# Causal attention of a two-layer mixer: head order of the value products, and mask and row maximum in one operation

### What does this kernel compute?

```python
def causal_block_attention(score_fn, v):
    ...
    def one_block(i):
        start = i * Q_BLOCK
        s = score_fn(start)
        qpos = start + jnp.arange(Q_BLOCK)
        s = jnp.where(kpos[None, :] <= qpos[:, None], s, -jnp.inf)
        p = jax.nn.softmax(s, axis=-1)
        return jnp.einsum('bhqk,bkhd->bqhd', p.astype(v.dtype), v)
```

### What does the change do?

Two things in the attention loop. In the value products the order of the loops is turned round: for each pair of heads, key block by key block, the head of the left half and the head of the right half follow each other; before, each head ran through its key blocks alone. In DVE's part the masking addition over two heads (diagonal columns only) and the reduction over two heads are replaced by one `tensor_tensor_reduce` per head, which adds the mask to all of the head's columns, writes them back and leaves the maximum; a small operation per bank then changes the sign of the two maxima. The mask of the older key block is a table of 128 zero columns (`clear`) ahead of `causal`, so the table that is loaded at the start grows from 773 to 901 columns.

```diff
-            ("freq1", 1), ("freq2", 1), ("causal", 128), ("iota", 128), ("eps", 1), ("row", 1)]
+            ("freq1", 1), ("freq2", 1), ("clear", 128), ("causal", 128), ("iota", 128), ("eps", 1), ("row", 1)]
...
-                for i in range(4):
-                    half, h = 64 * (i % 2), h0 + i
+                for pair in range(2):
                     for kb in range(qb + 1):
-                        mm = nc.tensor.matmul(k.bank[6 + u % 2][half:half + 64, (i // 2) * P:(i // 2) * P + P],
-                                              v[:, kb, h * HD:(h + 1) * HD], turned[u % 2][:, kb, i, :],
-                                              start=(kb == 0), stop=(kb == qb))
+                        for i in (2 * pair, 2 * pair + 1):
+                            half, h = 64 * (i % 2), h0 + i
+                            mm = nc.tensor.matmul(k.bank[6 + u % 2][half:half + 64, pair * P:pair * P + P],
+                                                  v[:, kb, h * HD:(h + 1) * HD], turned[u % 2][:, kb, i, :],
+                                                  start=(kb == 0), stop=(kb == qb), skip_group_check=True)
...
             def masked(u):
                 _, qb, _ = units[u]
+                window = k.tab[:, TAB["causal"].stop - P * (qb + 1):TAB["causal"].stop]
                 for b in range(2):
                     dve.wait_ge(*scores_done.at(2 * u + b + 1))
-                    diagonal = pairs[u % 2][b][:, :, qb * P:(qb + 1) * P]
-                    link(v.tensor_tensor(diagonal, diagonal, spread(k.t("causal"), 2), ALU.add))
-                    v.tensor_reduce(heads_max(u, b), pairs[u % 2][b][:, :, 0:P * (qb + 1)], AX, ALU.max, negate=True)\
-                        .then_inc(*max_ready.up())
+                    top = heads_max(u, b)
+                    for i in range(2):
+                        s = pairs[u % 2][b][:, i, 0:P * (qb + 1)]
+                        last = v.tensor_tensor_reduce(s, s, window, 1.0, LOWEST, ALU.add, ALU.max,
+                                                      accum_out=top[:, i:i + 1])
+                        last.then_inc(*S("dve_step").up())
+                    dve.wait_ge(*S("dve_step").last())
+                    v.tensor_scalar(top, top, -1.0, None, ALU.mult).then_inc(*max_ready.up())
```

More of the change, by code:

```diff
@@ L25 @@
 NEG = -1e30
+LOWEST = -3e38
 FFN_CHUNKS = 14
```

### Where does the old version spend its time?

How to read it: one execution, slowest core, us unless ns; L and a number is a source line. 1 busy time by engine, 2 the same in 40 slices (tenths; PEclk the granted TensorE clock), 3 DMA queues, 4 the chain that set the end, 5 groups by cost and what they waited for, 6 DMA issues and landing times. The chain is left out here.

```text
span 2371.2 us, 46296 instructions
## 1 busy us (share of the span) xinstructions
PE 2194.0 (93%) x21366; PEld 1340.2 (57%) x21366; DVE 664.2 (28%) x1235; ACT 316.7 (13%) x713; POOL 23.2 (1%) x21
## 2 busy tenths in 40 slices
PE   6999999999999999999999999899999997777775
PEld 5788888887634344443535344678889862212221
DVE  6863222345501101011001012345554331111110
ACT  2431000144200000000000000243132110000000
POOL 1000000010000000000000000000000000000000
PEclk9999999999999999999999999999999998777777
DMA  9668555701699999999999999533300679999998
GB/s 397 254 252 339 210 219 213 316 24 72 253 397 413 406 402 419 404 420 399 420 398 419 390 419 418 219 131 133 142 26 4 253 320 421 422 421 421 421 421 361
DMA packets 111468, 734.45 MB, mean 310 GB/s; under 512 B 12768, under 2 KB 16128, under 8 KB 36640
## 3 DMA queue, kind: packets, MB, share of 16 engines
q1 hardware_dynamic: 109328, 724.42, 75.4%
q0 software_dynamic: 1152, 4.19, 0.4%
q10 hardware_dynamic: 784, 2.75, 0.3%
HBM read 721.20 MB, written 10.09 MB: 308 GB/s over the span
## 5 line engine op out<-in xcount | busy, mean ns | idle before, releaser
L1550 PE MATMUL bank<-ring,moe_xg 128*32 128x512 f32 (+1 forms) x6144 | 580.8, 540 | 0.6 <-DVE moe_xg L1706 0.6
L1550 PEld LDWEIGHTS bank<-ring,moe_xg 128*32 128x32 f32 x6144 | 199.1, 110 | 377.2 <-issue 375.1
L1561 PE MATMUL bank<-ring,moe_turned 128*32 128x256 f32 x5376 | 291.5, 379 | 0.0
L1561 PEld LDWEIGHTS bank<-ring,moe_turned 128*32 128x32 f32 x5376 | 174.7, 110 | 117.1 <-issue 3.1
L1104 PE MATMUL bank<-h_chan,ring 128*128 128x256 f32 x896 | 195.6, 379 | 1.4 <-ACT h_chan L505 1.4
L1104 PEld LDWEIGHTS bank<-h_chan,ring 128*128 128x128 f32 x896 | 170.2, 190 | 24.7 <-issue 1.6
L2055 PE MATMUL bank<-ring,late 128*32 128x512 f32 x696 | 119.2, 784 | 54.5 <-DMA ring<-stream 54.4
L1745 DVE TENSOR_TENSOR moe_hidden<-moe_silu,bank 128x512 f32<-128x512 f32 (+1 forms) x48 | 26.9, 616 | 481.8 <-PE bank L1550 481.8
L2502 PE MATMUL bank<-h_chan,ring 128*128 128x256 f32 x672 | 148.0, 380 | 1.9 <-DVE h_chan L2607 1.9
L2502 PEld LDWEIGHTS bank<-h_chan,ring 128*128 128x128 f32 x672 | 127.0, 190 | 23.0 <-issue 6.3
L2055 PEld LDWEIGHTS bank<-ring,late 128*32 128x32 f32 x696 | 17.5, 121 | 151.2 <-DMA ring<-stream 131.3
(11 more groups left out here) (458 smaller groups left out, 2020.1 us busy)
## 6 DMA issues: line engine op xcount, KB each, us to landing
ring<-stream SPq DMA_DIRECT2D x257, 1024.0 KB, 22.4
ring<-wide SPq DMA_DIRECT2D x240, 1024.0 KB, 15.9
ring<-wide SPq DMA_DIRECT2D x128, 768.0 KB, 16.2
late<-stream SPq DMA_DIRECT2D x47, 1024.0 KB, 27.0
ada_slots<-stream SPq DMA_DIRECT2D x28, 1024.0 KB, 7.2
h_chan<-stream SPq DMA_DIRECT2D x9, 1024.0 KB, 26.7
rows<-zeros SPq DMA_DIRECT2D x8, 512.0 KB
moe_x_rows<-rows SPq DMA_DIRECT2D x28, 96.0 KB, 8.7
```

The source lines that it names most:

```text
L1550: mm = self.k.nc.tensor.matmul(banks[r][i * TILE:(i + 1) * TILE, 0:width], self.m.xg[:, r, t * TILE:(t + 1) * TILE], w[:, i, :], start=(t ...
L1561: mm = self.k.nc.tensor.matmul(self.sum_bank[r][q * TILE:(q + 1) * TILE, :], self.m.turned[:, r, n * TILE:(n + 1) * TILE], w[:, f2, q * T: ...
```

### How fast was the old version?

| what | value |
|---|---|
| median of 3 runs | 2372.66 us (2371.67 to 2374.9) |
| the profiled execution's own time | 2373.22 us |
| its span in the profile | 2371.2 us |
| mean granted TensorE clock | 0.959 of full speed |
| PE busy | 2194.0 us (93%) |
| DVE busy | 664.2 us (28%) |
| ACT busy | 316.7 us (13%) |
| HBM over the span | 308 GB/s |

### What did the forecast say?

The prediction took DVE to bound the attention loop. DVE's 32 banks (-1.6 to +0.6 us), value products (0) and table (a few tenths at most) summed to about -0.4 us: 2372.3 us, range 2368.5 to 2376.5 us.

### Faster or slower?

The edit hardly moved the run time (-0.16%).

The kernel after takes 2371.16 us (median of 20 runs, 2368.53 to 2375.14) against 2375.03 us for the kernel before (median of 20 runs, 2370.56 to 2378.91). The ratio is 0.9984, 95% interval 0.9978 to 0.999: 0.16% faster, 3.9 us by the medians.

What follows compares the result with a forecast made beforehand.

Steps and rivals of the forecast that it cites:

- DVE bounds the loop and its gain reaches the end: Attention loop: DVE busy 2.90 of 3.00 us, only its time counts; gain or loss reaches the end nearly whole.
- The value products count for nothing: PE's value products in the attention loop: alternation gives at most about 0.1 us per unit, PE isn't last; counted 0.
- The cost of DVE's new form: DVE's masking and maximum in the attention loop: 1.02 to 1.09 us per bank against 1.07, -1.6 to +0.6 us over 32.
- the sign change: Negation behind each bank's two heads on DVE: tiny operation like the 0.17 us reciprocal, 0.10 to 0.17 us counts.
- the scaled 0.46 us: DVE's custom operation per head, 256 columns: repeats every 0.46 us, scaled from 1.27 us per 1024 columns; two heads 0.92 us.
- The clock's dip may move by a microsecond either way: End of each attention loop: the clock's dip may move by a microsecond either way.
- A custom operation on PSUM that costs 0.1 us more per head, the way to slower (2379 us): DVE's whole-row write-back in PSUM: 0.1 us more per head than SBUF, 64 heads +6.4 us; slower by over 0.2%: 0.09.
- The larger table: Mask table loaded at the start: grows by 64 KB, a few tenths of a microsecond in the first stage at most.
- within 0.2%: Whole kernel time: no measurable change, chance 0.85 of within 0.2%; faster by over 0.2% 0.06, slower 0.09.

### Why was the prediction right in its range and wrong in its sum?

The main cause of the measured 0.16% is DVE's new form. With the new form alone the kernel took 2369.94 us, ratio to before 0.9986 (0.9977 to 0.9995), not to be told from the whole change (0.9984, 0.9978 to 0.999); with the new order of the value products alone the ratio was 1.0003 (0.9994 to 1.0013). By the traces the two attention stretches shrink by 2.41 and 2.65 us. About half, 1.28 and 1.21 us, is DVE's own shorter chain; the other half, 1.13 and 1.44 us, is TensorE's granted clock, which fell behind each loop before and did not after. This split is that of one traced execution of each kernel; what the clock did in the others no trace shows. The two make 5.06 us, within what the interval of the ratio allows (2.4 to 5.2 us of 2375), above the 3.9 us of the medians; the rest of the kernel behind the second loop scatters by more than the difference (1789.9 us in the trace before, 1791.5 to 1793.6 us in the traces of five other kernels that do the same there).

- **DVE bounds the loop and its gain reaches the end: right.** DVE was busy 2.90 of 3.00 us in the middle of the loop before and after. After the change it waits once a little longer for PE's scores: the masking behind the division of unit 4 starts 0.80 us after it, against 0.67 us before (layer 0). Between the two loops every kernel traced took 407.30 to 407.32 us, so what a loop gains is neither lost nor given back up to the second.
- **The value products count for nothing: right.** Sixteen records take 1.09 us in place of 1.15 us, on an engine that waits for DVE anyway. With that order alone the stretches were 33.53 and 33.78 us, against 33.37 and 33.68 us before.
- **The cost of DVE's new form: wrong, and this is the step that failed.** The prediction charged two heads 0.46 us each, from a loop elsewhere in which a 1024-column operation of the same kind repeats every 1.27 us, and the sign change behind them 0.10 to 0.17 us, together 1.02 to 1.09 us per bank against 1.07 us before: over the 32 banks -1.6 to +0.6 us. A bank costs 0.97 to 0.99 us with 256 columns (1.05 us for the first of layer 1), and 0.71 us with 128 (0.80 us before): 0.09 us saved, some 32 times, or 2.9 us, of which 2.49 us show between the first mask and the last division of the two layers.
  By its terms the two heads were right only by luck. In the loop that the 0.46 us came from every operation waits for the one ahead to be complete. In the new form the second head does not wait, and starts 0.35 us after the first, together with the first's read of the accumulator; the sign change does wait, and starts 0.55 or 0.56 us after the second head. That makes 0.90 or 0.91 us, by two misses that cancel, where 0.92 us was forecast. The term that was too large in the sum is the sign change: 0.07 or 0.08 us from its start to the next bank, in place of 0.10 to 0.17 us.
  How much hangs on the missing wait was measured. When a wait was put between the two heads, the second started 0.53 us after the first, a bank cost 0.53 + 0.53 + 0.07 = 1.13 us, and the kernel took 2376.76 us, ratio to before 1.0007 (0.9998 to 1.0016): the gain was gone. So a head that is waited for costs 0.07 us more here than the scaled 0.46 us; the tile lies in PSUM here and in SBUF there, but no run separates that from the width.
  The Trainium skill, page "VectorE: DVE Perf Modes", section "The DRAIN you can't avoid", states, from eight copies in a chain, that a semaphore behind each of them costs nothing extra. The custom operations of this case, which leave an accumulated value, do not agree: the wait between two of them cost 0.53 - 0.35 = 0.18 us, and the measurement decides. The section "Two Vector instructions with no wait between them" of the same page says that such an operation is two instructions, the main one and the read of the accumulator; the timeline shows just that pair.
- **"The clock's dip may move by a microsecond either way": named, but left out of the sum, with no sign.** It gave 2.57 us in the two layers. Before, after a stretch from 131 to 134 us in which PE was busy only 1.32 of 3.00 us (1.68 us of it one wait for DVE's division), the granted clock fell to the lower of its two levels, 1.2 GHz (0.52 of full speed over 575 to 578 us in layer 1), and ten filler records that take 1.38 us at 2.4 GHz took 2.09 and 2.41 us. With the shorter chain on DVE that wait is 1.51 us, and the clock stayed at 2.4 GHz in both layers. With the kernel before and filler products inside the wait, the stretches were 32.24 and 32.23 us in place of 33.37 and 33.68 us: the price of the fall, measured without a change on DVE.
  That the shorter wait is the reason for the held clock is only partly shown. In the four loops with a wait of 1.50 or 1.51 us the clock held, in the four with 1.68 or 1.69 us it fell, but in the kernel with the wait between the heads PE waited 1.79 us and the clock fell in one layer and held in the other. So the length of the wait does not decide alone, and ten loops are too few to say how far it raises the risk; what else decides stays open. The Trainium skill, page "TensorE: Matmul & The Clock Gate", section "What's actually happening", says that the clock follows how busy PE has been of late, and that the stretches over which this is judged run freely and do not start with the kernel. One trace with the same instructions and either outcome would fit that, but does not show it.
- **A custom operation on PSUM that costs 0.1 us more per head, the way to slower (2379 us): did not come as a whole.** The first head's operation took 0.42 or 0.43 us, as the addition of the same width that it replaces, though it writes the whole row back. But the period of the second head, to the sign change, was 0.10 us above the forecast 0.46 us; the first head's, 0.11 us below it, made up for that.
- **The larger table: nothing seen.** The program's table grew by 128 columns. The first score product starts at 107.24, 107.09 and 106.73 us in the three kernels with the larger table, and at 106.97, 107.15 and 106.71 us in three without.

The forecast time of 2372.3 us and its range held the measured 2371.16 us, but partly because it started from 2372.66 us, the median of three runs that lay low. The forecast change was -0.4 us, the measured one -3.9 us. The measured 0.16% lies only 0.04 points inside the forecast "within 0.2%", and its interval (0.10 to 0.22%) reaches past that.

### What carries over to other kernels?

Take the cost of an operation from rows in which it stands in the same kind of chain: one period of 0.46 us, read where each operation waits for the one ahead, stood for one of 0.35 us (not waited for) and one of 0.56 us (waited for). Where an operation leaves an accumulated value, issue several independent ones and wait once behind the last: the one wait more cost 0.15 us per bank here. In a loop bounded by another engine, look also at where TensorE waits longest: behind a wait of 1.7 us at the end of this loop the granted clock fell and cost another 1.1 to 1.5 us, and ten filler records in the wait removed that in the one trace with them.

### What did the hardware show that was not expected?

- The read of the accumulator and the next custom operation start together when no wait stands between them (both at 108.73 us). With a wait the next one starts 0.18 us later.
- Plain operations show the like. In the kernel before, the reduction waits for the addition ahead of it (start 117.20, 0.42 us long) and starts 0.46 us after it; the next addition does not wait for the reduction and starts at 118.27, 0.61 us after it, 0.08 us before its record ends. Without the wait the reduction would have started after some 0.42 - 0.08 = 0.34 us, by estimate; no run took that wait out, as the reduction reads what the addition wrote.

```profile
117.66 0.69 DVE L982 TENSOR_REDUCE sums<-bank 128x2 f32<-128x512 f32 x1
```

- Two passes through the same instructions in one execution, both with PE waiting 1.79 us, went with the clock down in one (ten filler records 2.50 us) and up in the other (1.38 us): 34.67 against 33.11 us for the stretch.
